# Rows of peer_v fetched once per distinct expert, through a list made on the chip

## The edit

The peer_u gathers all come first; the list of the distinct experts among the core's 8192 picks is made on the chip while they run, by one-hot matrices: PE counts the experts in a 128x128 map, DVE numbers the ones that occur, PE and DVE look up each pick's number, and PE scatters the expert's id to a place in a 128x64 index (the rest of the index is set to 16384, above the bounds check, which skips that row). DVE does these steps behind dots 24, 26 to 33, 34, 36 to 43 and 44. The peer_v gathers then go by that index, still 64 of up to 128 rows each, into 12 slots shared with peer_u. The weights are made for all tokens at once behind the last dot, as a 128x64 matrix per chunk, and only then PE sums. Twelve matmuls whose result is not read stand on PE behind dot 61. The g2 pieces move behind w_q; PE takes the last eight of them two at a time between batches of one-hots.

```diff
-         + pair_loads("out0", "out2") + pair_loads("out1", "out3") + ada_loads("g2", 0, 8) + pair_loads("wq0", "wq2")
-         + pair_loads("wq1", "wq3") + ada_loads("g2", 8))
+         + pair_loads("out0", "out2") + pair_loads("out1", "out3") + pair_loads("wq0", "wq2") + pair_loads("wq1", "wq3")
+         + ada_loads("g2"))
-LEAVES = {LOAD[("wq1", 0)]: 4}
+HOT_SLOTS = (12, 13)
...
-GATHERS = []
-for _j in range(PICKS):
-    GATHERS.append(("u", _j))
-    while sum(table == "v" for table, _ in GATHERS) < _j + 1 - u_lead(_j):
-        GATHERS.append(("v", sum(table == "v" for table, _ in GATHERS)))
...
+CHUNKS = PICKS
+BATCH = 16
+GATHERS = [("u", j) for j in range(PICKS)] + [("v", c) for c in range(CHUNKS)]
-G_SLOTS = 15
+G_SLOTS = 12
+AT_RANK, AT_LOOK, AT_PLACE, AT_HOT, AT_INDEX = 24, 26, 34, 36, 44
+G2_FIRST = 8
+BUSY = 12
...
POOL
-                if n < G_SLOTS - 1:
-                    await_used(pool, sorted(LAST_USE)[n])
...
+                if n < G_SLOTS:
+                    await_used(pool, gather_after[n])
+                elif GATHERS[n - G_SLOTS][0] == "u":
+                    pool.wait_ge(dotted, GATHERS[n - G_SLOTS][1] + 1)
                 else:
-                    pool.wait_ge(gather_free[s], n // G_SLOTS)
+                    pool.wait_ge(summed, GATHERS[n - G_SLOTS][1] + 1)
...
+                    if j == 0:
+                        pool.wait_ge(index_made, 1)
+                    pool.indirect_dma_start(gathered[s][:, :], None, pv_d[:, :],
+                                            bass.IndirectOffsetOnAxis(ap=index[:, j:j + 1], axis=0),
+                                            bounds_check=last_expert, oob_is_err=False).then_inc(gathered_in[s], 16)
...
ACT
-            for j in range(PICKS):
-                act.wait_ge(dotted, j + 1)
-                order.link(act.activation(acts[:, j:j + 1], dots[:, j:j + 1], ACT.Gelu))
-                order.link(act.activation(wgt[:, j:j + 1], acts[:, j:j + 1], ACT.Copy,
-                                          scale=gate[:, j // TOPK, j % TOPK:j % TOPK + 1]))
...
-                act.activation(diag[:, j % DIAGS, :], pair[:, :], ACT.Copy, scale=wgt[:, j:j + 1]).then_inc(diag_made, 1)
...
+            def one_hot(dst, minus, first, n, sem_made):
+
+                for t in range(n):
+                    order.mark(act.activation(dst[:, t, :], iota[:, :], ACT.Abs, bias=minus[:, first + t:first + t + 1]))
+                order.settle()
+                order.link(act.activation(dst[:, :, :], dst[:, :, :], ACT.Relu, scale=-1.0, bias=1.0))
+                act.sem_inc(sem_made, 1)
...
+            for b in range(OWN // BATCH):
+                if b >= 2:
+                    act.wait_ge(m_added, per_batch * (b - 1))
+                one_hot(hot[b % 2], minus_id[:, 0, :], b * BATCH, BATCH, hot1_made)
+                for i in range(per_batch):
+                    if b:
+                        act.wait_ge(m_added, per_batch * (b - 1) + i + 1)
+                    one_hot(hot2[i], minus_id[:, 1, :], b * BATCH + i * GROUP, GROUP, hot2_made)
+                for i in range(BATCH // LOOK):
+                    copied(f"ht{b * BATCH // LOOK + i}", hot_t_kept, hot_t[b][:, i * LOOK:(i + 1) * LOOK, :],
+                           bank(f"ht{b * BATCH // LOOK + i}").rearrange("p (t n) -> p t n", t=LOOK))
+            act.wait_ge(job_done, JOB["m"] + 1)
+            for b in range(2):
+                one_hot(hot[b], minus_id[:, 1, :], b * BATCH, BATCH, hot1_made)
+            for i in range(2):
+                act.wait_ge(looked, 2 * i + 2)
+                one_hot(hot2[i], minus_id[:, 1, :], 2 * BATCH + i * GROUP, GROUP, hot2_made)
+            act.wait_ge(slot_made, 1)
+            for b in range(OWN // BATCH):
+                one_hot(hot[b], minus_p, b * BATCH, BATCH, hot_p_made)
+
+            order.link(act.activation(acts[:, 0:1], minus_p[:, 0:1], ACT.Gelu))
+            act.wait_ge(dotted, PICKS)
+            act.activation(acts[:, :], dots[:, :], ACT.Gelu).then_inc(acted, 1)
+            for g in range(OWN // GROUP):
+                copied(f"w{g}", w_kept, w_slot[:, :, g * GROUP:(g + 1) * GROUP].rearrange("p c t -> p t c"),
+                       bank(f"w{g}").rearrange("p (t c) -> p t c", t=GROUP))
...
DVE
+            def look_up(n):
...
+                for i in range(LOOK):
+                    t = g * LOOK + i
+                    ones2 = hot[t // BATCH][:, t % BATCH, :] if g < 8 else hot2[t // GROUP % 2][:, t % GROUP, :]
+                    order.mark(dve.scalar_tensor_tensor(junk[:, i, :], bank(f"look{n}")[:, i * NK:(i + 1) * NK], 1.0, ones2,
+                                                        ALU.mult, ALU.mult, accum_out=rank_t[:, t:t + 1]))
...
+            def hot_experts(g):
...
+                order.link(dve.tensor_tensor(e[:, :, CHUNKS:], *one_of_chunks(g), ALU.is_equal))
+                order.link(dve.tensor_tensor(e[:, :, 0:CHUNKS], e[:, :, CHUNKS:],
+                                             e_t[:, g * GROUP:(g + 1) * GROUP].unsqueeze(2).to_broadcast([P, GROUP, CHUNKS]),
+                                             ALU.mult))
...
-            take_dots(0, PICKS)
+            for j in range(PICKS):
+                take_dot(j)
+                if j == AT_RANK:
+                    rank_experts()
+                if 0 <= j - AT_LOOK < OWN // LOOK // 2:
+                    look_up(2 * (j - AT_LOOK))
+                    look_up(2 * (j - AT_LOOK) + 1)
+                if j == AT_PLACE:
+                    place()
+                if 0 <= j - AT_HOT < OWN // GROUP:
+                    hot_experts(j - AT_HOT)
+                if j == AT_INDEX:
+                    list_experts()
...
PE
-            add_ada("g2", 0, 2)
...
-            add_ada("g2", 8)
...
+            add_ada("g2", 0, G2_FIRST)
...
+            for b in range(OWN // BATCH):
+                pe.wait_ge(hot1_made, b + 1)
+                for i in range(BATCH // LOOK):
+                    out = claim(f"ht{b * BATCH // LOOK + i}")
+                    for t in range(LOOK):
+                        mm = pe.transpose(out[:, t * P:(t + 1) * P], hot[b % 2][:, i * LOOK + t, :], ident[:, :])
+                    finish(mm)
+                for i in range(BATCH // GROUP):
+                    pe.wait_ge(hot2_made, b * BATCH // GROUP + i + 1)
...
+                    for t in range(GROUP):
+                        mm = pe.matmul(m, hot[b % 2][:, i * GROUP + t, :], hot2[i][:, t, :],
+                                       start=b == 0 and i == 0 and t == 0, stop=last and t == GROUP - 1)
...
+                more = (KD - G2_FIRST) * BATCH // OWN
+                add_ada("g2", G2_FIRST + b * more, G2_FIRST + (b + 1) * more)
...
+            unread = claim("y1")
+            pe.wait_ge(dotted, PICKS - 3)
+            for _ in range(BUSY):
+                pe.matmul(unread, ident[:, :], hot[0][:, 0:LOOK, :].rearrange("p t n -> p (t n)"), start=True, stop=True)
...
+            pe.wait_ge(w_kept, OWN // GROUP)
             outs = [claim(f"y{c}")[i * OWN:(i + 1) * OWN, :] for i in range(2) for c in range(2)]
-            for j in range(PICKS):
+            for j in range(CHUNKS):
                 n = GATHER[("v", j)]
                 s = n % G_SLOTS
-                pe.wait_ge(diag_made, j + 1)
                 pe.wait_ge(gathered_in[s], 16 * (n // G_SLOTS + 1))
                 for c in (0, 2, 1, 3):
-                    mm = pe.matmul(outs[c], diag[:, j % DIAGS, :], gathered[s][:, c * CH:(c + 1) * CH],
-                                   start=j == 0, stop=j == PICKS - 1)
+                    mm = pe.matmul(outs[c], w_slot[:, j, :], gathered[s][:, c * CH:(c + 1) * CH],
+                                   start=j == 0, stop=j == CHUNKS - 1)
...
+                if j < CHUNKS - 1:
+                    mm.then_inc(summed, 1)
```

More of the change, by code:

```diff
@@ L123 @@
 BANK = {name: n % 7 for n, name in enumerate(JOBS)}
-BANK |= {"g2r0": 0, "g2r1": 1, "y0": 5, "y1": 6, "fold_z2": 0}
+GROUP, LOOK = 8, 4
+BANK |= {"ids": 0, "m": 5, "base": 6, "slots": 6, "wt": 2, "g2r0": 0, "g2r1": 1, "y0": 5, "y1": 6, "fold_z2": 0}
+BANK |= {f"ht{i}": 1 + i % 4 for i in range(OWN // LOOK)}
+BANK |= {f"look{i}": i % 5 for i in range(OWN // LOOK)}
+BANK |= {f"w{i}": (3 + i) % 5 for i in range(OWN // GROUP)}
 ADA_BANK = 7
-JOBS += ["g2r0", "g2r1", "y0", "y1", "fold_z2"]
+JOBS += (["ids"] + [f"ht{i}" for i in range(OWN // LOOK)] + ["m", "base"] + [f"look{i}" for i in range(OWN // LOOK)]
+         + ["slots", "wt"] + [f"w{i}" for i in range(OWN // GROUP)] + ["g2r0", "g2r1", "y0", "y1", "fold_z2"])
 JOB = {name: n for n, name in enumerate(JOBS)}
@@ L303, in build_layer @@
         assert const_at[0] <= nc.sbuf_usable_end, (const_at[0], nc.sbuf_usable_end)
-        gather_at = [slot_at[SLOT[n]] for n in sorted(LAST_USE)] + [UT + 16 * KB]
+        gather_after = sorted(LAST_USE[n] for n in range(SLOTS) if n not in HOT_SLOTS)
+        gather_at = [slot_at[SLOT[n]] for n in gather_after]
         assert len(gather_at) == G_SLOTS
```

(143 more changed lines are left out.)

150 lines of the change are left out of this document (99 added, 51 removed).

## The computation

```python
def _peer(u, wq, subkeys, pu, pv):             # pu, pv: (16384, 2048) float32
    qh = (ut @ wq).reshape(T, PEER_HEADS, 2, PEER_KEY_DIM // 2)          # 8 heads
    scores = jnp.einsum('thpd,hpnd->thpn', qh, subkeys)
    top_s, top_i = lax.top_k(scores, PEER_TOPK)                          # 16
    cand = top_s[:, :, 0, :, None] + top_s[:, :, 1, None, :]
    best_s, best_c = lax.top_k(cand.reshape(T, PEER_HEADS, PEER_TOPK * PEER_TOPK), PEER_TOPK)
    ...
    expert = i1 * N_KEYS + i2
    gate = jax.nn.softmax(best_s.astype(jnp.float32), axis=-1).astype(u.dtype)
    ...
        act = jax.nn.gelu(jnp.einsum('pd,phkd->phk', xb, pu[eb]), approximate=False)
        return jnp.einsum('phk,phkd->pd', gbk * act, pv[eb])
    ...
u = _modulate(x, sh2, sc2)                     # LN(x) * (1 + scale) + shift
y = _peer(u, peer_wq, peer_subkeys, peer_u, peer_v)
x = _post_norm(ALPHA * x + g2[:, None, :] * y, ln2_w, ln2_b)
```

## Where the time went without the edit

| | |
|---|---|
| time, median of 3 | 994.62 us (992.82 to 996.86) |
| profiled execution, its own time | 1004.5 us |
| its span on the slowest core | 1002.6 us |
| PE busy, DVE busy, ACT busy, POOL busy | 67%, 27%, 14%, 18% |
| DMA traffic over the span | 327.10 MB, mean 326 GB/s |
| chain of waits: DMA, PE, DVE | 63%, 28%, 3% |
| chain: gathers of peer_v, of peer_u | 25%, 11% |

### Its profile

How to read it: one execution, slowest core, us unless ns; L and a number is a source line. 1 busy time by engine, 2 the same in 40 slices (tenths; PEclk the granted TensorE clock), 3 DMA queues, 4 the chain that set the end, 5 groups by cost and what they waited for, 6 DMA issues and landing times.

```text
span 1002.6 us, 8758 instructions; the slowest of 8 cores (998.6 to 1002.6 us)
## 1 busy us (share of the span) xinstructions
PE 667.5 (67%) x2856; PEld 243.3 (24%) x2856; DVE 270.4 (27%) x422; ACT 143.0 (14%) x324; POOL 183.0 (18%) x157
## 2 busy tenths in 40 slices
PE   0665677999889989997877535556454555565453
PEld 0311034566255532232223101111111111111111
DVE  4100003103131010002312685333323333333334
ACT  0620043101011010020022111111111111111110
POOL 4000000000000000000000325734434343434200
PEclk9977569599888868887869855765677765655675
DMA  9999999999999999999999999999999999999991
GB/s 261 336 335 340 339 341 317 341 340 339 329 333 334 339 340 322 341 336 337 332 340 338 331 336 336 334 332 339 340 318 341 342 335 331 331 344 333 325 342 50
DMA packets 46437, 327.10 MB, mean 326 GB/s; under 512 B 5977, under 2 KB 5977, under 8 KB 6771
## 3 DMA queue, kind: packets, MB, share of 16 engines
q1 hardware_dynamic: 26157, 189.56, 56.5%
q0 software_dynamic: 18560, 134.23, 39.7%
q10 hardware_dynamic: 1676, 2.75, 0.9%
HBM read 325.99 MB, written 0.52 MB: 326 GB/s over the span
## 4 chain that ended last, share of the span: by engine, by line
DMA 63%; PE 28%; DVE 3%; issue 2%; SPq 2%; ACT 1%; POOL 1%; DVEq 0%; ACTq 0%; POOLq 0%
DMA gathered<-peer_v,expert 25%; DMA slot<-w_ada 17%; DMA gathered<-peer_u,expert 11%; DMA slot<-w_in 7%; PE ps L1024 5%; PE ps L957 5%; PE ps L1003 4%; PE ps L1166 4%; DMA slot<-w_q 3%; PE ps L1245 2%; PE ps L1118 2%; PE ps L1006 2%; SPq L401 2%; PE ps L977 1%; PE ps L1055 1%
## 5 line engine op out<-in xcount | busy, mean ns | idle before, releaser
L1245 PE MATMUL ps<-gathered,diag 128*64 128x512 f32 x512 | 204.7, 944 | 170.5 <-DMA gathered<-peer_v,expert 170.5
L456 POOL DMA_INDIRECT gathered<-peer_u,expert x64 | 89.4, 1397 | 675.5 <-DVEq L877 540.6
L885 DVE SCALAR_TENSOR_TENSOR gathered<-gathered,u_twice 128x2048 f32<-128x2048 f32 x64 | 146.7, 2292 | 236.2 <-DMA gathered<-peer_u,expert 233.0
L957 PE MATMUL ps<-slot,cond_pad 128*32 128x512 f32 x768 | 135.8, 816 | 103.8 <-DMA slot<-w_ada 103.8
L1245 PEld LDWEIGHTS ps<-gathered,diag 128*64 128x64 f32 x512 | 50.6, 193 | 324.4 <-issue 324.3
L456 POOL DMA_INDIRECT gathered<-peer_v,expert x64 | 83.0, 1297 | 80.5 <-PE ps L1245 40.7
L957 PEld LDWEIGHTS ps<-slot,cond_pad 128*32 128x32 f32 x768 | 22.1, 124 | 187.4 <-issue 186.6
L593 ACT ACTIVATE acts<-dots 128x1 f32<-128x1 f32 x64 | 13.0, 203 | 312.8 <-DVEq L888 312.6
L627 DVE TENSOR_TENSOR mods<-ps,mods 128x512 f32<-128x512 f32 x6 | 4.2, 692 | 129.7 <-PE ps L957 129.7
L1003 PE MATMUL ps<-slot,u_own 128*64 128x512 f32 x128 | 38.6, 734 | 0.3 <-DMA slot<-w_in 0.3
L1166 PE MATMUL ps<-p_n,xn 128*128 128x256 f32 x128 | 37.2, 456 | 1.8 <-DVEq L756 1.8
(11 more groups left out here) (225 smaller groups left out, 434.6 us busy)
## 6 DMA issues: line engine op xcount, KB each, us to landing
slot<-w_ada SPq DMA_DIRECT2D x96, 1024.0 KB, 22.5
slot<-w_in SPq DMA_DIRECT2D x44, 1024.0 KB, 21.5
slot<-w_out SPq DMA_DIRECT2D x16, 1024.0 KB, 21.9
slot<-w_q SPq DMA_DIRECT2D x16, 1024.0 KB, 28.6
xn<-x_nat SPq DMA_DIRECT2D x4, 1024.0 KB, 12.3
slot<-w_kt SPq DMA_DIRECT2D x4, 1024.0 KB, 18.8
sk_t<-subkeys ACTq DMA_DIRECT2D x1, 1024.0 KB, 11.7
gathered<-peer_u,expert POOLq DMA_INDIRECT x64, 42.4
```

The lines of the kernel that those rows point to most:

```text
L456: pool.indirect_dma_start(gathered[s][:, :], None, (pu_d if table == "u" else pv_d)[:, :], bass.IndirectOffsetOnAxis(ap=expert[:, j:j + 1] ...
L885: order.link(dve.scalar_tensor_tensor(gathered[s][:, :], gathered[s][:, :], 1.0, u2_twice[:, :], ALU.mult, ALU.mult, accum_out=dots[:, j:j ...
L957: mm = pe.matmul(ps[32 * c:32 * c + 32, ADA_BANK, :], cond_pad[:, k, :], w[:, c, :], start=k == 0, stop=k == KD - 1)
L1245: mm = pe.matmul(outs[c], diag[:, j % DIAGS, :], gathered[s][:, c * CH:(c + 1) * CH], start=j == 0, stop=j == PICKS - 1)
```

## Expected

DMA was taken to bound the kernel from 540 to 975 us: 994.6 - 74 (repeated rows) + 28 (g2 waits) + 5 (look-ups) + 5 (weight chain) + 2 (sums' start) = 961 us, 8 times in 10 between 930 and 994 us.

## Measured

The edit cost 2.1% of the run time.

The changed kernel takes 1014.31 us (median of 4 runs, 1013.28 to 1019.88), the kernel before 994.88 us beside it: a ratio of 1.0207, 95% interval 1.0165 to 1.0249. (The ratios of this document are taken over the single runs and can differ from the quotient of the two medians by up to 0.2 points.) It is 19 us slower, where 961 us was predicted.

A forecast was written before the change was run, and what follows sets the result against it.

The forecast's parts named there:

- DMA bounds the stage and repeated rows come off it: From 540 to 975 us DMA share is 0.99 or 1.00; skipping repeated peer_v rows takes 25 MB, 74 us, off it.
- 63% of the picks are distinct, 74 us saved: Of 8192 draws over 16384 experts, an estimated 63% are distinct (79% if spread evenly), saving 25 MB, 74 us of DMA.
- Gathers 4 to 11 wait for the g2 pieces: Between one-hot batches of about 19 us, some 60 us of gathers run at half speed: 25 to 30 us of DMA idle.
- DVE's look-ups make it about 5 us too slow: During the peer_u gathers (200 us), DVE gets some 50 us of look-ups beside 64 dots of 2.3 us: about 5 us over.
- No sum before the last dot and the chain of weights: Before the first sum, a chain of about 20 us against 24 us of gathers in flight: 5 us of DMA idle.
- PE keeps up in the sums at the higher clock: In the 64 sum chunks PE takes 1.9 us each at 2.4 GHz, DMA 2.0, so DMA paces; 2 us lost at start.
- The strongest way to a slower kernel: Picks 79% distinct (42 us saved) and PE at low clock in the sums, 243 us: some 1080 us; no chance of its own.

## Afterwards

### Why the prediction was wrong

The main cause of the slower kernel: DMA, which bounded it, was left idle twice, for 47 us while slots were held by weight pieces that PE took only between batches of one-hots, and for 33 us between the last dot and the first sum. The 20 MB of peer_v rows saved (60 us at 335 GB/s) do not cover 80 us. With the held pieces taken in one go before the one-hots the kernel took 971.3 us, with the making of the weights left out 982.5 us, and with both 0.945 of the time of the kernel before. Only the first of the three still computes the layer: it is 2.5% faster than the kernel before.

Point by point:

- *DMA bounds the stage and repeated rows come off it.* Right. With all rows fetched again the kernel took 1061.9 us, 48 us more.
- *63% of the picks are distinct, 74 us saved.* 70% were on the profiled core; 60 us. Missed by 14 us; the 63% were an estimate without a row.
- *Gathers 4 to 11 wait for the g2 pieces (parts of a weight matrix), at half speed for some 60 us: 25 to 30 us idle.* The mechanism and the length of a batch were right (18 us measured, 19 estimated), the term was mis-sized: two gathers of 1 MB need 6.3 us of DMA, and in a batch of 18 us that is a third, not a half (the DMA share was 0.29 and 0.30). The prediction's own 3.15 us a gather and 19 us a batch give that third. From 580 to 660 us 47 us were idle, and closing that wait alone gave 43 us.
- *DVE's look-ups make it about 5 us too slow.* Near in size: without the first wait DMA stayed at 0.96 or more up to the last dot but for one stretch of 20 us at 0.63, 7 us. But the prediction's terms, 50 + 64 x 2.3 = 197 us beside 200 us of gathers, give no excess, so the 5 us were not worked out and luck has a part in them. In the changed kernel itself the term was some 2 us (0.92 and 0.97 from 780 to 820 us).
- *No sum before the last dot and the chain of weights, about 20 us, against 24 us in flight: 5 us idle.* This step failed most, on both sides. The chain took 38.7 us from the end of the last dot. The prediction names no row for the 20 us and no price for PE in it (and 20 us against 24 would leave nothing idle, so its 5 us have no working); PE sets it, with 64 matmuls of 64 columns (two records each, each record with a load of 128 columns) in 27.2 us at a granted clock of 0.50, and DVE waits 6.5 us for the unread matmuls in front of it. And DMA had only some 13 us of work left, not 24 (its share falls to 0.29 in 845 to 850 us): DVE had become the pace of the dots (2.21 us from one to the next), and a peer_v gather is 47 MB / 64 = 0.74 MB, 2.2 us of DMA, so the gathers it released were landing as fast as they were issued. Idle 33 us, worth 32 us in time.
- *PE keeps up in the sums at the higher clock.* Right: PE was at 1.00 from 880 us on, 20 us of busy time for 12 chunks, 1.7 us each (1.9 estimated), and DMA back at 1.00.

With the three measured terms the sum is 994.9 - 60 + 47 + 33 = 1015 us, and 1014.3 us were measured; by what closing each wait gave in time, it is 994.9 - 60 + 43 + 32 = 1010 us, and some 5 us stay with the rest. The strongest way to a slower kernel had been sought in the low clock during the sums; it lay in the two waits ahead of them, and in the second of these the low clock was a part.

The clock in the chain is read from rows. It was 0.85 from 830 to 840 us, with the unread matmuls of 512 columns, 0.50 in every stretch of 5 us from 845 to 870 us, though PE was busy in all of it with the matmuls of 64 columns, and 1.00 from 880 us with the sums, of 512 columns. So what the unread matmuls did for the clock was lost before the sums, and with them left out the kernel took 1012.7 us, no difference shown, with a chain 5 us shorter.

What the low clock cost in the chain can be estimated. In the kernel with all rows fetched, core 1 began the same weight matmuls at the higher clock and lost it 2.5 us later, with PE busy throughout (stretch and its length in us; busy us and instructions of PE, of its weight loads, of DVE, ACT and POOL; granted clock, DMA share, GB/s):

```profile
838.00:839.00 1.00, 1.00 (x12) 1.00 (x10) 0.83 (x2) 0.00 (x0) 0.00 (x0) 1.00 0.99 328
...
841.00:842.00 1.00, 1.00 (x6) 1.00 (x7) 0.07 (x1) 0.00 (x0) 0.00 (x0) 0.50 1.00 336
```

A load and its matmul follow each other there every 0.112 us at 1.00 and every 0.213 us at 0.50. For 128 of them that is 14 and 27 us, so by this estimate the low clock cost about 13 of the 38.7 us of the chain. No run kept the clock up to test it.

The Trainium skill (TensorE: Matmul & The Clock Gate, "What's actually happening") has the lower level as the default, which activity of PE releases; from 845 to 870 us the trace shows busy PE without that release, and the measurement decides here. From the same page of the Trainium skill ("LDWEIGHTS (loading the stationary operand)"), whose rule is the number of columns / 1.2 in ns, a load of 128 columns is an estimated 107 ns; here a load and its matmul of 64 columns together took 112 ns at the higher clock and 27.2 us / 128 = 213 ns at the lower.

### What to carry to other kernels

When the stage is bound by DMA, a change that takes bytes away must be counted in idle DMA: list every place where the new order makes a transfer wait (a slot held by an unrelated piece, a barrier before the first reader), and compare each wait with the work that is really in flight then, not with the number of slots. When one engine issues the gathers in order, as POOL does here, it stops at the first that has no free slot, so one slow holder of a slot stops all behind it (POOL stood for 32.7 us and then 16 us a batch). And time a chain by the slowest engine in it at the clock it will have: many narrow matmuls with a full weight load each are not free because PE has been idle (27.2 us for 64 of them here).

### What the runs showed of the hardware

- A row that an indirect gather skips by its bounds check costs far less DMA time than a fetched one: 2451 of 8192 rows skipped took 20.07 MB off the queue, and with them fetched the kernel was 48 us longer (one run), where 20.07 MB at 335 GB/s are 60 us. The packet count stays (18560 in both); the skipped rows appear as packets under 512 B.
- The counter "HBM read" on the page did not show it: 325.99 MB before and after, while the moved bytes fell from 327.10 to 307.13 MB. In this case it is of no use to see skipped rows.
- PE busy for 25 us on end with 128x64 matmuls in f32 and 128x128 weight loads was granted 0.50; in the sums, with 128x512 ones, it was granted 1.00 from 880 us on. From 760 to 780 us, with 128x128 matmuls in f32, PE was busy for 11.2 of 20 us and was granted 0.97.
- A 128x128 weight load and its 128x64 matmul in f32 follow each other every 0.112 us at a granted clock of 1.00 and every 0.213 us at 0.50.
